# An encoder layer on eight cores: the gain rows scaled behind the ninth column group, and refilled residual rows taken up one tile later

## The diff under test

ACT's two multiplications of G1 and B1 by alpha move from the head of `_ffn` to behind the second silu of column group j = 8 of pass 0 (the ninth), with the wait for the four loads in front of them. And in the tile loop of the down stage the three steps on the refilled residual rows move one iteration back: tile t0+4 is taken up in iteration 1 in place of 0, tile t0+5 in iteration 2 in place of 1 (t0 is the first tile of the pass), by ACT, DVE and POOL alike. The loads of these rows, the arithmetic and the number of instructions stay as they are.

```diff
@@ scalar
-                act.wait_ge(cg, 64)
-                act.mul(out=G1[:], in_=G1[:], mul=ALPHA)
-                act.mul(out=B1[:], in_=B1[:], mul=ALPHA).then_inc(a_g, 1)
                 for p in range(NP):
                     for j in range(NJ):
                         for c, (c0, cn) in enumerate(CH):
...
                             act.activation(out=sgq[u % 2][:, 0:cn], in_=gu_bank(u, 0)[:, 0:cn],
                                            func=AF.Silu).then_inc(si, 1)
+                        if p == 0 and j == 8:
+                            act.wait_ge(cg, 64)
+                            act.mul(out=G1[:], in_=G1[:], mul=ALPHA)
+                            act.mul(out=B1[:], in_=B1[:], mul=ALPHA).then_inc(a_g, 1)
                         if 14 <= j < 18:
                             r_apply(p * NTT + j - 14)
...
-                        if n + 4 < (p + 1) * NTT:
-                            r_apply(n + 4)
+                        if p * NTT < n and n + 3 < (p + 1) * NTT:
+                            r_apply(n + 3)
@@ vector
-                        if n + 4 < NTT:
-                            r_mul(t0 + n + 4)
+                        if n >= 1 and n + 3 < NTT:
+                            r_mul(t0 + n + 3)
@@ gpsimd
-                        if n + 4 < t0 + NTT:
-                            r_add(n + 4)
+                        if t0 < n and n + 3 < t0 + NTT:
+                            r_add(n + 3)
```

## The program it belongs to

```python
h = layer_norm(DN_ALPHA * x + mix, ln1_g, ln1_b)
g, up = jnp.split(h @ w_gate_up, 2, axis=-1)
f = (jax.nn.silu(g) * up) @ w_down
y = layer_norm(DN_ALPHA * h + f, ln2_g, ln2_b)
```

## Where the time went without the edit

| | us |
|---|---|
| three runs | 1102.24, 1117.91, 1218.37 (median 1117.91) |
| the profiled execution's own time | 1100.94 |
| its span on the slowest core (core 2) | 1099.4 |
| spans of the eight cores | 1086.6 to 1099.4 |
| busy on core 2: PE, DVE, ACT, POOL | 933.8, 529.3, 372.7, 297.4 |

### Its profile

One profiled execution on the slowest core, in us unless ns is written; L12 is line 12 of the kernel. 1 busy time (PEld: TensorE's weight loads), 2 busy tenths in 40 slices (PEclk: granted clock), 3 DMA queues, 4 the chain that ended last, 5 costly groups with the idle time before them and its releaser, 6 DMA issues.

```text
span 1099.4 us, 22584 instructions; the slowest of 8 cores (1086.6 to 1099.4 us)
## 1 busy us (share of the span) xinstructions
PE 933.8 (85%) x8708; PEld 529.1 (48%) x8708; DVE 529.3 (48%) x930; ACT 372.7 (34%) x561; POOL 297.4 (27%) x259
## 2 busy tenths in 40 slices
PE   1588888789889888776639999899999989999986
PEld 0255554435445446444325565345556435655532
DVE  6999784656756747453212232442223343223254
ACT  5654435344465464443221231212122112113110
POOL 2278230430520510502001023421104322013142
PEclk9887787998998998895969999999999999999998
DMA  8945425633514223049158995208865414865011
GB/s 209 234 112 77 97 41 121 112 78 114 118 36 137 85 97 107 2 140 191 57 148 194 227 193 83 77 39 194 170 100 87 93 48 124 162 98 96 21 58 77
DMA packets 47352, 122.46 MB, mean 111 GB/s; under 512 B 8400, under 2 KB 20432, under 8 KB 47248
## 3 DMA queue, kind: packets, MB, share of 16 engines
q0 software_dynamic: 16592, 45.91, 26.8%
q1 hardware_dynamic: 30656, 75.10, 21.7%
HBM read 142.84 MB, written 30.10 MB: 157 GB/s over the span
## 4 chain that ended last, share of the span: by engine, by line
PE 66%; DVE 17%; issue 7%; ACT 3%; DMA 3%; POOL 2%; DVEq 1%; SPq 0%; POOLq 0%; ACTq 0%
PE BIG L1788 19%; PE d_down L1800 12%; PE ACC L1788 10%; PE ACC L734 6%; PE BIG L623 4%; PE ACC L545 3%; PE ACC L541 3%; DVE stats L1117 1%; PE ACC L705 1%; DVE M L1102 1%; DVE G L1284 1%; PE ACC L695 1%; DMA d_r1q<-z_sc 1%; PE ACC L736 1%; PE TP L523 1%
## 5 line engine op out<-in xcount | busy, mean ns | idle before, releaser
L1788 PE MATMUL BIG<-d_hT,d_wgu 128*128 128x256 bf16 (+1 forms) x1376 | 232.4, 327 | 23.7 <-DVE d_actT L1890 23.7
L1788 PEld LDWEIGHTS BIG<-d_hT,d_wgu 128*128 128x128 bf16 x1376 | 135.2, 98 | 113.9 <-issue 24.4
L1800 PE MATMUL d_down<-d_wdn,d_actT 128*128 128x512 bf16 x792 | 175.3, 384 | 9.0 <-DVE d_z L1851 9.0
L1890 DVE TENSOR_TENSOR d_actT<-BIG,d_sgq 128x512 bf16<-128x512 f32 (+1 forms) x88 | 49.0, 558 | 185.9 <-PE BIG L1788 156.8
L1800 PEld LDWEIGHTS d_down<-d_wdn,d_actT 128*128 128x128 bf16 x792 | 78.2, 99 | 105.0 <-issue 14.8
L1788 PE MATMUL ACC<-d_hT,d_wgu 128*128 128x256 bf16 (+1 forms) x688 | 118.0, 325 | 0.5 <-DVE d_actT L1890 0.5
L1915 POOL DMA_DIRECT2D d_wgu<-w_gate_up x62 | 33.2, 535 | 272.0 <-PE BIG L1788 189.2
L1822 ACT ACTIVATE d_sgq<-BIG 128x512 bf16<-128x512 f32 (+1 forms) x88 | 43.0, 490 | 170.9 <-PE BIG L1788 163.3
L541 PE MATMUL ACC<-tT,w_inb 128*128 128x512 bf16 (+1 forms) x288 | 76.0, 425 | 16.1 <-ACT sg L983 5.5
L1788 PEld LDWEIGHTS ACC<-d_hT,d_wgu 128*128 128x128 bf16 x688 | 67.2, 98 | 44.8 <-issue 1.0
L523 PE MATMUL TP<-identb,xb 128*128 128x128 bf16 x416 | 35.7, 239 | 45.0 <-ACT xb L854 30.9
(11 more groups left out here) (199 smaller groups left out, 1349.9 us busy)
## 6 DMA issues: line engine op xcount, KB each, us to landing
d_wgu<-w_gate_up POOLq DMA_DIRECT2D x66, 512.0 KB, 7.7
z_sc<-xr SPq DMA_DIRECT2D x18, 512.0 KB, 4.4
d_r1q<-z_sc SPq DMA_DIRECT2D x18, 512.0 KB, 12.4
xt<-xprev SPq DMA_DIRECT2D x16, 512.0 KB, 17.9
xt<-xmain SPq DMA_DIRECT2D x16, 512.0 KB, 6.2
xr<-xmain SPq DMA_DIRECT2D x16, 512.0 KB, 10.6
y_main<-d_yo SPq DMA_DIRECT2D x16, 512.0 KB, 2.7
wdn_bf<-w_down POOLq DMA_DIRECT2D x11, 512.0 KB, 11.0
```

What stands on the lines that cost most here:

```text
L1788: ins = pe.matmul(gu_bank(u, g)[:, 0:cn], lhsT=wgu[b][:, kt, g * 128:(g + 1) * 128], rhs=hT[p % 2][:, kt, c0:c0 + cn], start=kt == 0, stop ...
L1800: ins = pe.matmul(dnb[h][:], lhsT=actT[:, j, n * 128:(n + 1) * 128], rhs=wdn[:, j, h * 512:(h + 1) * 512], start=j == 0, stop=j == NJ - 1)
L1890: dv.tensor_tensor(out=actT[:, j, c0:c0 + cn], in0=gu_bank(u, 1)[:, 0:cn], in1=sgq[u % 2][:, 0:cn], op=ALU.mult).then_inc(am, 1)
```

## Forecast, written ahead of the run

PE, 85% busy, was taken as the bound, idling at the head and in down-stage waits. Core 7, slowest: 1098.9 - 16.5 - 9.8 = 1072.6, with 1.54 us around the span 1074 us; range 1064 to 1092.

## Timing with the edit

The edit saved 2.7% of the run time.

The changed kernel takes 1071.69 us (median of 4 runs, 1069.44 to 1074.16). Against the kernel before the ratio is 0.9727, with a 95% interval of 0.9682 to 0.9772: faster, by about 30 us. The forecast was 1074 us with a ratio of 0.976. The profiled execution took 1073.37 us, its slowest core, now core 0, 1071.8 us. The ratio 0.9727 is that of the changed kernel's median to 1101.8 us, the middle of the two fast executions of the kernel before (1101.38 and 1102.24 us); its two slow ones, 1117.91 and 1218.37 us, are left out.

A forecast was written before the change was run, and what follows sets the result against it.

The forecast's parts named there:

- Head: Start of `_ffn`: PE starts 3.0 us behind POOL's first instruction, gaining 17.5 us on core 2, 16.5 on core 7.
- The multiplications at group 8: ACT behind group 8's second silu: they fit in 2.22 us of idling, 0.3 us to spare; cost 0, at most 4.5.
- Refilled rows: Down stages: PE's three waits and the clock's drop behind them go, 12.4 us on core 2, 9.8 on core 7.
- the sum: Both parts taken off each core's span: 1069.5 us for core 2, 1072.6 us for core 7.
- The margin of 0.7 us: Down stage, tiles 2 and 3: DVE's addition ends 0.7 us before PE needs the bank.
- DMA engines: Pass 0: gain loads queue 6.7 us beside the weights; cover of weights and residual rows holds, cost 0, at most 9.1.
- the price of 1.7 us a load: SP's queue in pass 0: one load costs 1.7 us of all 16 engines, four gain loads 6.7 us.
- Which core ends last: End of the kernel: core 7 becomes the slowest at 1072.6 us.
- Waits that form again (1): Down stages: a 0.7 us margin is missing and PE's waits return, 1084 us; chance 0.10.
- weights late (2 and 3): Pass 0: weight loads late and PE waits, up to 1085 us (2, chance 0.12) or 1108 us (3, chance 0.04).
- a late release (4): Head: something else holds the first silu, PE starts near 560, 7.5 us less gain, 1082 us; chance 0.06.
- rival 2: Pass 0: gain loads push weights or residual rows beyond their cover and PE waits, up to 1085 us; chance 0.12.

The follow-up runs named there:

- The head alone: Kernel before with only the two multiplications moved behind group 8, refilled rows as before: 1087.9 us, ratio 0.9865.
- The experiment behind group 1: Whole change, but the wait for the gain loads and the two multiplications behind group 1, not group 8: ratio 0.9833, 530.7 us from the barrier.
- thin-margin kernel: Whole change plus two more bn_stats on DVE behind each `r_mul` of the down stage: ratio 0.9795, 526.0 us from the barrier.
- Four more loads: Whole change plus four more loads of the same size beside the gain loads, same queue and semaphore: ratio 0.9723, 521.7 us from the barrier.
- eight more: Whole change plus eight more loads of the same size beside the gain loads: ratio 0.9793, 531.7 us from the barrier.

## Review

### Why the prediction came out, and the term that didn't

- **Head.** Right in place and size: PE starts 3.1 us behind POOL's first instruction (3.0), and on core 2 of the kernel before it was 20.5. The head alone brings 14.4 us on a median core, where the two slowest cores were worked out at 17.5 and 16.5. Two things lie between. These two cores had waited longest for the gain rows: on the median core PE's start moved from 18.9 to 3.1 us behind POOL's first instruction, 15.8 us. And the kernel with the head alone lost 1.1 us to longer waits at L1800. The experiment behind group 1 shows that the price was the wait, not the multiplications.
- **The multiplications at group 8.** 0 us taken, 0.3 us of cover forecast; 0.33 measured, and no table load.
- **Refilled rows.** All three waits gone, the clock with them. From the barrier the sum gave 1069.5 - 547.97 = 521.5 us for core 2 and 1072.6 - 549.96 = 522.6 us for core 7; 521.2 and 521.6 were measured. Of the 1.0 us on core 7 half is a term of the sum: 792 matmuls at the full level take 171.4 us, not 6 x 28.65 = 171.9. The margin of 0.7 us was 0.8, counted the same way, and the thin-margin kernel shows that there is no other cover behind it; what PE could really spare was 0.5 us. The cause was narrower than the change: tile 5's row alone, and of it the load behind SP's wait.
- **DMA engines.** That the weights' landing has cover and that SP's own later loads take the delay was right. The size of the queue was near for the four gain loads: residual rows came 5.9 us later in the median of pass 0 (21.4 against 15.5 us, both core 2; 4.8 us in the mean of the eight cores), 6.7 us were worked out. Four more loads cost not 6.7 but 12.9 us on core 2 and 15.4 us in the mean. The step that failed is the price of 1.7 us a load: it is a load's share of all 16 engines' time, and the working took it for the delay. Beside the full weight stream the measured delay is 12.9 / 4 = 3.2 us a load on core 2 and 15.4 / 4 = 3.9 in the mean. It fits with the share that SP's queue gets there: from 560 to 610 us on core 2 of the kernel with four more loads it has 44.1% of the engines and the weights' queue 57.8%, which gives 1.7 / 0.44 = 3.9 us, an estimate. Why the first four loads cost less isn't shown; the engines stood at 0.96 before and at 1.02 after, so some of their time may have been free. The step didn't decide the forecast, since the rows have 31 us.
- **Which core ends last.** Core 7 was forecast, core 0 it was. `_ffn` takes the same time on all cores now, so the order is set by `_front`, whose length differs from run to run by more than the cores' difference in `_ffn`. The total came out 0.7 us from the profiled execution's and 2.4 us from the median, and that it is so close is partly luck: it was built on two cores' `_front` of one execution. From the barrier on, where `_front` has no part, the sum is off by 0.3 and 1.0 us.
- **Rivals.** Waits that form again (1), weights late (2 and 3) and a late release (4) all didn't happen. The mechanism of rival 2 is real for the residual rows: with four more loads it costs 6 us on one core and 1 to 2 us on two, with eight more it is part of the 10.4 us of every core.

### What to carry to other kernels

Where an engine's queue opens a stage with a wait for data that only a much later step needs, move the wait to the consumer's neighbourhood and count the cover in the units of the engine that sets the pace: here the wait behind group 8, 40 us behind PE's first matmul, cost nothing, and the one behind group 1 cost PE up to 10.1 us. When a wait of the bounding engine traces back to a load, look at what stands ahead of the load in its queue: moving the load ahead of a store and moving its user one tile back did the same. A part of a program that starts at a barrier is best compared from the barrier on, where the cores of the changed kernel agree within 1 us though their spans differ by 8. And before a margin of tenths is read from a trace, count the matmul records: one that was missing at the start moved it by 0.2 us here.

### What the runs showed of the hardware that wasn't expected

- A casting weight stream on POOL's queue is little slowed by a long queue on SP's: with four, eight and twelve loads of 512 KB ahead in SP's queue its loads of pass 0 landed after at most 11.5, 12.4 and 11.9 us on the eight cores (medians 9.7 to 10.6 us; in the kernel before at most 11.3, medians 7.3 to 8.8), while the slowest of SP's residual rows went from 26.7 to 41.3 and 43.9 us.
- PE's waits below 1 us left the granted clock at 1.00 (six waits of up to 0.8 us in the thin-margin kernel), while behind a wait of 3.09 us it stood at 0.57 for the next 4 us. At about 3 us it went either way on the same core: behind the 3.05 us wait of pass 2 in the kernel before, core 2, it stayed at 1.00, and behind one of 2.83 us in the kernel with the head alone it stood at 0.61. Behind the shorter idle stretch at the head (5.8 us) it stood at 0.50 from 553 to 557 us and at 0.99 from 557 to 561.
